# Eight expert weight conversions moved from the router stage to the expert stage of a hybrid retention and MoE block

### What does this kernel compute?

```python
def _hier_moe(u, p):                       # 16384 tokens, 2048 on each core
    t = u.reshape(b_ * l_, d_)             # d_ = 1024
    grp_p = softmax(t @ p['w_router_grp'] + p['b_router_grp'])        # 4 groups
    grp_w, grp_idx = lax.top_k(grp_p, 1)
    exp_logits = t @ p['w_router_exp'] + p['b_router_exp']            # 4 x 8 experts
    ...
    top_w, top_i = lax.top_k(softmax(in_grp), 2)
    ...
    for e in range(32):
        h = silu(t @ p['w_exp_gate'][e]) * (t @ p['w_exp_up'][e])     # 1024 -> 512
        y = y + combine[:, e:e + 1] * (h @ p['w_exp_down'][e])        # 512 -> 1024

def _layer(...):
    ...
    h_lat = layernorm(ALPHA * h_lat + gt_m * mix, ln1_g, ln1_b)
    moe = _hier_moe(h_lat * (1 + sc_f) + sh_f, p)
    return layernorm(ALPHA * h_lat + gt_f * moe, ln2_g, ln2_b)
```

### What was edited?

The eight conversions of the router stage are issued in the expert stage, in front of the weight gathers of slots 5, 7, ... 19, and GpSimd waits for all of them before slot 24's gather. Before the first slot it waits for 24. `convert` now counts rows in quarters of an expert, and each call still makes one DMA of a whole expert. The number of slots of an expert is the count of thresholds below its number of rows; the first threshold goes from 0 to -1, so that an expert without rows takes a slot too, and slot s can't hold an expert beyond number s. The gathers of slots 0 to 23 name only the rows of 24 experts as their source.

```diff
-        def convert(e, count):
-            for ex in range(s_cvt.n // 16, s_cvt.n // 16 + count):
-                s_cvt.on(e.dma_start(out=wx_d[ex * 128:(ex + 1) * 128, :], in_=w_ex[ex * 128:(ex + 1) * 128, :]), 16)
+        next_row = itertools.count(0, 32)
+
+        def convert(e, quarters):
+            rows = [next(next_row) for _ in range(quarters)]
+            s_cvt.on(e.dma_start(out=wx_d[rows[0]:rows[-1] + 32, :], in_=w_ex[rows[0]:rows[-1] + 32, :]), 16)
...
-                convert(e, 1)      # three places in the stages up to mixing
+                convert(e, 4)
...
+        LATE = (5, 7, 9, 11, 13, 15, 17, 19)
...
                 for t in range(NT):                       # p3d_pool
                     i = t % 2
-                    if t % 2 == 0:
-                        convert(e, 1)
                     e.wait_ge(s_hn.s, t + 1)
...
-                e.wait_ge(s_cvt.s, 16 * NE)               # p4_pool
+                e.wait_ge(s_cvt.s, s_cvt.n)
...
                     if s >= 5:
                         e.wait_ge(s_dn.s, s - 4)
-                    s_ew[bf].on(e.indirect_dma_start(out=EWB[:, bf * EW:(bf + 1) * EW], out_offset=None, in_=wx_d,
+                    if s in LATE:
+                        convert(e, 4)
+                    if s == NE - len(LATE):
+                        e.wait_ge(s_cvt.s, s_cvt.n)
+                    s_ew[bf].on(e.indirect_dma_start(out=EWB[:, bf * EW:(bf + 1) * EW], out_offset=None,
+                                                     in_=wx_d[0:(NE - (len(LATE) if s < NE - len(LATE) else 0)) * 128, :],
                                                      in_offset=bass.IndirectOffsetOnAxis(ap=wgtix[:, s:s + 1], axis=0),
...
     cst[:, C_J8:C_J8 + 16] = 128.0 * np.arange(16)        # _consts
+    cst[:, C_J8] = -1.0
```

More of the change, by code:

```diff
@@ L1 @@
 import contextlib
+import itertools
 import math
```

### What does the profiler show before the change?

One profiled execution on the slowest core, in us unless ns is written; L12 is line 12 of the kernel. 1 busy time (PEld: TensorE's weight loads), 2 busy tenths in 40 slices (PEclk: granted clock), 3 DMA queues, 4 the chain that ended last, 5 costly groups with the idle time before them and its releaser, 6 DMA issues. The chain is left out here.

```text
span 3067.8 us, 42336 instructions; the slowest of 8 cores (2986.1 to 3067.8 us)
## 1 busy us (share of the span) xinstructions
PE 2085.4 (68%) x9831; PEld 912.8 (30%) x10008; DVE 1344.2 (44%) x2397; ACT 1033.9 (34%) x2109; POOL 847.2 (28%) x919
## 2 busy tenths in 40 slices
PE   1377947888887885476769997445427888868830
PEld 1143422333333332222324443223212333323310
DVE  2576103545554554277664443434552222212247
ACT  1177213465555554233364431212201111111112
POOL 2033112323222222153321112323322233322324
PEclk9699978999999897688989998666659999989965
DMA  9542377998769974589276666879529777892057
GB/s 171 111 138 73 49 92 97 114 117 107 110 89 117 112 100 59 79 111 111 38 117 83 83 62 112 144 126 157 136 88 300 270 269 260 279 290 61 22 170 282
DMA packets 208413, 406.80 MB, mean 133 GB/s; under 512 B 118737, under 2 KB 160353, under 8 KB 200769
## 3 DMA queue, kind: packets, MB, share of 16 engines
q0 software_dynamic: 162224, 301.81, 58.2%
q1 hardware_dynamic: 45970, 102.28, 10.0%
HBM read 608.50 MB, written 165.16 MB: 252 GB/s over the span
## 5 line engine op out<-in xcount | busy, mean ns | idle before, releaser
L150 PE MATMUL pp_ps<-ewb,sb_xtr 128*128 x987 | 317.1, 387 | 55.5 <-issue 33.7
L150 PE MATMUL pp_ps<-wvg,sb_u_own 128*128 128x512 bf16 x991 | 260.1, 404 | 9.6 <-DVE sb_vv L1024 5.3
L150 PE MATMUL pp_ps<-ewb,sb_htr 128*128 x483 | 163.4, 407 | 82.2 <-DVE sb_htr L2032 77.6
L2008 ACT ACTIVATE sb_sgm<-pp_ps 128x512 f32<-128x512 f32 x63 | 37.6, 597 | 526.9 <-PE pp_ps L150 526.9
L2044 DVE SCALAR_TENSOR_TENSOR sb_yb<-pp_ps,sb_wslot,sb_gtrow 128x512 f32<-128x512 f32 x126 | 88.8, 747 | 250.5 <-PE pp_ps L150 130.2
L150 PE MATMUL pp_ps<-sb_u_own,sb_wz 128*128 128x512 bf16 x501 | 125.6, 411 | 80.9 <-DVE sb_zext L1256 63.4
L150 PEld LDWEIGHTS pp_ps<-ewb,sb_xtr 128*128 128x128 bf16 x1008 | 97.9, 97 | 277.6 <-issue 274.9
L150 PE MATMUL pp_ps<-wmo,sb_zc 128*128 128x512 bf16 x246 | 84.3, 503 | 109.9 <-DVE sb_hp L1706 96.2
L1913 POOL DMA_INDIRECT sb_xg<-tm_s,sb_tokix x63 | 63.4, 1007 | 342.4 <-PE pp_psc L1943 317.6
L1016 DVE SCALAR_TENSOR_TENSOR sb_t<-pp_ps,sb_fm,sb_coso 128x512 f32<-128x512 f32 x64 | 48.1, 751 | 234.9 <-ACT sb_qb L946 234.9
L150 PEld LDWEIGHTS pp_ps<-wvg,sb_u_own 128*128 128x128 bf16 x1024 | 103.7, 103 | 154.7 <-issue 56.5
(11 more groups left out here) (332 smaller groups left out, 4554.7 us busy)
## 6 DMA issues: line engine op xcount, KB each, us to landing
wx_s<-w_ex POOLq DMA_DIRECT2D x32, 3072.0 KB, 32.8
sb_wgj<-w_in POOLq DMA_DIRECT2D x64, 256.0 KB, 5.1
y<-y_s SPq DMA_DIRECT2D x32, 512.0 KB, 6.4
sb_wad<-w_ada POOLq DMA_DIRECT2D x32, 384.0 KB, 25.8
wvg<-w_in POOLq DMA_DIRECT2D x24, 512.0 KB, 11.6
sb_xt<-xa SPq DMA_DIRECT2D x18, 512.0 KB, 3.5
sb_xt<-xo SPq DMA_DIRECT2D x16, 512.0 KB, 4.8
retT_s<-sb_retT SPq DMA_DIRECT2D x32, 256.0 KB, 8.8
```

Source lines behind the costliest of these rows:

```text
L150: return pe.matmul(out, lhsT=lhsT, rhs=rhs, start=start, stop=stop)
L2008: s_sl.on(e.activation(SGM[s % 2][:], PS[(s % 2) * 2][:], AF.Silu))
```

### How long did it take before?

| what | value |
|---|---|
| time, median of 3 runs | 3058.93 us (3053.95 to 3061.88) |
| the profiled execution's own time | 3068.8 us |
| its span on the slowest core (core 0) | 3067.8 us |
| spans of the 8 cores | 2986.1 to 3067.8 us |
| PE, PEld busy | 2085.4 us (68%), 912.8 us (30%) |
| DVE, ACT, POOL busy | 1344.2, 1033.9, 847.2 us |
| software DMA queue, share of 16 engines' span | 58.2% |
| hardware DMA queue | 10.0% |
| conversions (`wx_s<-w_ex`) | 32 of 3072 KB, median 32.8 us from issue to landing |

### Faster or slower?

The edit cost 4.0% of the run time.

The changed kernel takes 3191.2 us (median of 4 runs, 3182.01 to 3196.37) against 3060.4 us for the kernel before (median of 4, 3053.95 to 3098.31): ratio 1.0397, 95% interval 1.031 to 1.0485. It is slower by about 130 us by the medians, and the forecast of 3112 us with a range up to 3155 us missed it. In some executions a die's four cores show a lower granted clock and the time is some per cent longer; these count in the medians but not in the ratios, and where too few others were left for a ratio, their times are given.

What follows compares the result with a forecast made beforehand. It took the nearly full DMA engines to bound the expert stage's early slots, and TensorE's pace those behind the twentieth. 3059 - 100 (router stage) + 160 (expert stage) = 3119 us, shaded to 3112, range 3062 to 3155.

Steps and rivals of the forecast that it cites:

- The router stage gives its store waits back: Router stage: without conversions sharing the DMA engines, nearly all of VectorE's 109.0 us store wait goes; 100 us off.
- The expert stage pays for the volume: Expert stage, slots 5 to 19: the moved 200 us of DMA work meets nearly full engines; 160 us on.
- the lead of the weight gathers: Expert stage: weight loads running two to three slots ahead give about 20 us back, once.
- the price of a conversion: Read in the router stage: 200 us of DMA work for eight conversions, 25 us each, carried to the expert stage.
- The 7 us of shading for skipped gathers: Whole kernel: the sum of 3119 us lowered to 3112 us for skipped loads of repeated experts.
- That a burst in front of the scatter adds to it: Expert slots: a copy issued before its slot's scatter delays the scatter that VectorE's output buffers wait for; no separate size.
- That the bound of one slot adds no work: Expert stage: one slot per expert at least adds nothing, since 63 slots run in any case.
- The way to the other side: Expert stage: conversions fill DMA gaps and idle time, cost only 80 us, kernel ends at 3039 us; faster 0.12.

### Why the direction was right and the size wrong

The main cause, outright: the eight conversions were moved from a stage that paid about 93 us for them into slots where the sixteen DMA engines were already 84% busy, and there they cost 217 us. With the eight late conversions left out and nothing else changed in the slots' work, the kernel took 2974.2 us, against 3191.2 us with them and about 3060 us before.

**The router stage gives its store waits back: right in mechanism, the term somewhat too large.** The forecast took 100 us off, because VectorE's 109.0 us of waiting for the residual's store were queueing behind conversions. All of that wait is gone, and the store's median landing fell from 9.4 to 2.6 us. But nearly all of the wait was to become time, and that step missed: on the same core the tiles became 96 us shorter, because VectorE waits 27.5 us in place of 16.5 us for TensorE's product with the router weights. It is also one core's wait: over the eight cores it was 73.5 to 109.0 us (median 104), and the tiles became 55 to 96 us shorter (median 89). The kernel with the late conversions left out, which has the shorter stage alone, took 0.9696 of the time before, 93 us less; by the medians 3060.4 and 2974.2 us it is 86 us. The term was 7 to 14 us too large. The Trainium skill (DMA: Bandwidth & Descriptors, "Issuing engines are not separate DMA queues") states that DMAs started by different engines run on the same 16 DMA engines and interleave. By that rule the store, issued by SyncE, and the conversion, issued by GpSimd, compete, and the two landings agree.

**The expert stage pays for the volume: right in mechanism, and the term was mis-sized.** The forecast put 160 us on; it is 217. It took eight conversions at 25 us, less what gaps in the DMA engines and the lead of the weight gathers would absorb. On one core, from slot 5's gather to slot 22's, the stretch went from 176 to 389 us and the software queue's share of it from 83.1% (146 us) to 97.5% (379 us):

| term | forecast | measured |
|---|---|---|
| engine time of a conversion | 25 us | (379 - 146) / 8 = 29 us |
| eight of them | 200 us | 233 us |
| absorbed by gaps of the engines | about 20 us | 20 us (28 us idle of 176, 8 idle of 389) |
| absorbed by the lead of the weight gathers | about 20 us | nothing seen: the stretch grew by 389 - 176 = 213 us |

In any stretch the busy time added less the idle time taken is the time added, so the 213 us by itself doesn't test the lead. Had the lead given 20 us back, all slots together would have grown by about 193 us; against the kernel with the late conversions left out they grew by 204 to 219 us on the eight cores (median 211), and the whole kernel by 217 us.

So two steps failed. First, the price of a conversion was read from the router stage and carried over; in the slots it is 29 us. Second, the lead of two to three slots was counted as slack. The waits say why it wasn't: the weights were not what ran out first. GpSimd also issues the scatter into the same queue, and VectorE needs the scatter's output buffer again three slots later. VectorE's wait for it went from 40.9 to 292.4 us, and TensorE's wait for VectorE's copies from 18.3 to 179.6 us, while TensorE's own wait for weights went from 4.0 to 27.5 us only. The forecast named the wait for the scatter, and then gave the lead back all the same. No run gave the scatter more buffers, so this account of the lead is read from waits and not tested. The 7 us of shading for skipped gathers had no ground either, as the 85.1% busy share that the sum used already held the skipped ones.

**That a burst in front of the scatter adds to it: wrong.** The forecast said, without a price, that a copy issued ahead of the same slot's DMAs delays the scatter. With the same bytes in quarters, spread over the slots, the kernel took 3198.8 us, and with each conversion behind its slot's scatter 3198.2 and 3199.5 us, both no better than 3191.2. With 97.5% to 98.8% of the engines' time taken in all three kernels, the scatter was late whatever stood directly ahead of it.

**That the bound of one slot adds no work: right.** Put alone into the kernel before, it gave a ratio of 1.0003 (0.9967 to 1.004).

**The way to the other side**, that gaps would take most of the conversions and they would cost only 80 us, needed engines with room. They had 28 us of it in 176 us. Where there is room it does hold: four conversions in quarters lengthened the time from the first to the last weight gather by 97 us at slots 5 to 20, and by 24 us at slots 46 to 61. In the part of those with the engines 14% busy, ten quarters cost 3 us.

The chances (0.81 for slower) leaned the right way, and the range's upper bound was too low by 36 us. From 3112 us to the measured 3191.2 us it is 79 us: 57 us by which the expert stage was taken too low (217 in place of 160, of which the price explains about 33 and the lead about 20), 14 us of the router stage (86 in place of 100), the 7 us of shading, and 1 us by which the kernel before was measured longer.

### What carries over to other kernels?

Before moving a transfer, take its engine time and compare that with the idle DMA time of the very stretch that it moves to. Here 233 us of engine time met 28 us of idle time, 213 us were paid, and cutting or reordering the transfers brought nothing. Don't count the buffer lead of one stream as slack before looking at the other streams of the same queue: here the tightest was the scatter of the results, not the weights. And a wait that disappears in one stage can be worth less than what the same bytes cost in the next, even when that next stage shows TensorE, not DMA, as its busiest engine on average (over all slots of one core before, TensorE's matmuls 501 of 614 us, 82%, and the DMA engines 73%).

### What did the runs show of the hardware?

- A memory-to-memory conversion of one expert (6.3 MB read as float32, 3.1 MB written as bfloat16) took 24.0 us at least from issue to landing, and 25 us of the engines' time each in the router stage. In the slots it took 29 us each next to weight gathers. In the nearly empty slots of the run with four conversions in quarters it was hardly cheaper: (0.88 x 100 - 0.14 x 98) / 10 = 7.4 us a quarter, 30 us an expert. Some pieces issued earlier landed in that window too; by the bytes moved (11.9 MB against 3.7, 10.4 quarters) it is 28 to 29 us. So gathers of weights beside it on the same core don't make the higher price; what makes it is left open, the other cores' traffic included.
- Counted as memory traffic, 9.4 MB in 29 us is 325 GB/s, and the gathers of before moved 48.06 MB in 146 us of queue time, 329 GB/s. The two agree, which would fit a limit of the memory rather than of the engines; no run here separates them. The Trainium skill (HBM Reference, "Specifications (TRN2)") gives about 358 GB/s as a core's effective share. By that figure a conversion would take an estimated 26 us; the 29 us measured in the slots lie above it, and the 25 us of the router stage slightly below, so there the measurement decides.
- With TensorE waiting, its granted clock in slots 5 to 22 fell from 0.96 of 2.4 GHz to 0.69 as a mean over the stretch. The same 603 matmuls took 149.16 us in place of 141.95: 7 us more, at most a small part of the 213 us by which the stretch grew.
- Pieces of a quarter landed after a median 51.1 us on a full queue and whole experts after 62.7 us: a quarter of the size took four fifths of the time. Landing time there depended far more on what was queued than on the transfer's own size.
